# Block attention's pairs interleaved, adaptive sums from the ninth tile on, the first slab split between the input's tiles, one query in another bank

### What does this kernel compute?

```python
for l in range(2):                                   # first block, 16 + 256 tokens, width 1024
    u = rms_norm(h) @ w_in[l]                        # q, k, v of four mixers and the gate logits
    merged = sum_n (branch_n @ w_branch[l, n]) * sigmoid(gates_n)
    h = h + rms_norm(merged @ w_out[l])
    f = conv3(rms_norm(h) @ w_up[l])                 # 2 x 2816 columns
    h = h + rms_norm((gelu(gate) * val) @ w_down[l])
for i in range(2):                                   # second block, 256 tokens
    mod = silu(c) @ ada_w[i] + ada_b[i]              # 9 x 1024 values
    x = x + 0.5 * mod[2] * swiglu(rms_norm(x) * (1 + mod[1]) + mod[0])
    x = x + mod[5] * mixer_i(modulated rms_norm(x))  # i = 0: convolutions, i = 1: pooling and attention
    x = x + 0.5 * mod[8] * swiglu(modulated rms_norm(x))
# with 256 tokens the block attention is causal attention of 8 heads of 64 inside one block:
s = where(dist >= 0, q @ k.T / 8 - slope * dist, -inf)
o = softmax(s) @ v
```

### Which lines change?

Seven edits. (1) The very first slab's high part is made after the fourth input tile on ScalarE and its low part after the fifth on VectorE, where both came after the eighth. (2) The first linear-attention query of each layer goes to bank 6, where it shared bank 0 with its neighbours. (3) In block attention the value slab comes before the scores, and the next pair's query and key slabs stand before this pair's first and second head's output; ScalarE and VectorE follow that order. (4) The modulation's tiles: none in the first nine tiles of the wide feed-forward, and one in each of the first four tiles of the merge. (5) The low parts of two groups of branches are made one latent head earlier. (6) In SwiGLU, the low part issued at tile (1, 0) comes before the first product. (7) The last four slabs of the convolution mixer's output are all split by VectorE.

```diff
@@ -294,6 +294,8 @@
                 return n if name[2] < FZ else (n - 2 * FZ) % 4
+            if name[0] == "bq" and name[2] == 0:
+                return 6
             if name[0] in ("down", "down2"):
@@ -320,7 +322,7 @@
             name = STREAM[n][0]
-            if name[0] in ("up", "gu") and name[2] < 4:
+            if name[0] in ("up", "gu") and name[2] < 4 or name[0:2] == ("mix", 0) and name[2] >= 4:
                 return dve_
@@ -347,7 +349,7 @@
 
-        ADA = {"head": 2, "mla": 2, "merge": 4, "early": 0}
+        ADA = {"head": 2, "mla": 2, "merge": 4, "early": 1}
         ALL, TEXT, SHIFTED = slice(0, T), slice(0, N2), slice(0, N2 + 2)
@@ -863,32 +865,45 @@
...
+            def moba_scores(i):
+
+            def moba_out(i, m):
...
+            def moba():
+                project(("moba", 0, 0), TEXT, (act_, "q", ("M", 0, 0)), [(dve_, "xs_lo", 4, k) for k in range(KD)])
+                project(("moba", 0, 1), TEXT, (act_, "k", ("M", 0, 0)))
+                for i in range(4):
+                    project_tokens(("moba", i, 2), (act_, "v", ("M", 0, i)), QT2)
+                    moba_scores(i)
+                    project(("moba", i, 3), TEXT, (act_, "pu", i))
+                    if i < 3:
+                        project(("moba", i + 1, 0), TEXT, (act_, "q", ("M", 0, i + 1)))
+                    moba_out(i, 0)
+                    if i < 3:
+                        project(("moba", i + 1, 1), TEXT, (act_, "k", ("M", 0, i + 1)))
+                    moba_out(i, 1)
@@ -1031,8 +1045,9 @@
                     act.activation(sq[:, k, :], h[:, k, :], ACT.Square).then_inc(*sig(act_, "sqt", l, k))
+                    if l == 0 and k == 3:
+                        high(0)
                 if l == 0:
-                    high(0)
                     halves(("lat", 0, 0))
@@ -1609,31 +1624,46 @@
...
+            def moba_q(i):
+                copy(("moba", i, 0), "q_a", q_a[:, 0:N2], ("q", ("M", 0, i)), (pe_, "s", ("M", 0, i), 3), 0.125, N2)
+
+            def moba_k(i):
+                copy(("moba", i, 1), "k_a", k_a[:, 0:N2], ("k", ("M", 0, i)), (pe_, "s", ("M", 0, i), 3), 1.0, N2)
+
+            def moba_out(i, m):
...
+            def moba():
+                moba_q(0)
+                moba_k(0)
+                for i in range(4):
+                    un = ("M", 0, i)
+                    halves(("moba", i, 2))
+                    act.wait_ge(*used(("moba", i, 2)))
+                    before("v_a", pe_, "pv", un, 1)
+                    act.activation(v_a[:, 0:2, :], bank[slab_bank(("moba", i, 2))][:, 0:2 * P].rearrange("p (t n) -> p t n", t=2),
+                                   ACT.Copy).then_inc(*sig(act_, "v", un))
+                    halves(("moba", i, 3))
+                    for n in range(4):
+                        act.wait_ge(*at(dve_, "s", un, n))
+                        act.activation(s_sb[:, n, 0:N2], s_sb[:, n, 0:N2], ACT.Exp, scale=-1.0, bias=small[:, MX + n:MX + n + 1],
+                                       accum_out=small[:, SUM + n:SUM + n + 1]).then_inc(*sig(act_, "e", un, n))
+                    act.wait_ge(*used(("moba", i, 3)))
+                    act.activation(pu[:, i, HP:HP + N2], bank[slab_bank(("moba", i, 3))][:, 0:N2], ACT.Copy).then_inc(*sig(act_, "pu", i))
+                    if i < 3:
+                        moba_q(i + 1)
+                    moba_out(i, 0)
+                    if i < 3:
+                        moba_k(i + 1)
+                    moba_out(i, 1)
@@ -1758,7 +1787,8 @@
                         undivided(("top", l), k, par(l, "mix_pre", k), ALL, ALL)
-                    low(0)
+                        if k == 4:
+                            low(0)
                 low_halves("lat", l, 0)
@@ -2075,9 +2105,9 @@
                     for x in range(4):
-                        if hd == 1:
+                        if hd == 0:
                             branch_low(l, 12 + x, br[:, 12 + x, :])
-                        elif hd == 2:
+                        elif hd == 1:
                             branch_low(l, x, br[:, x, :])
@@ -2185,7 +2215,7 @@
                     hidden(j)
-                    if j % 2:
+                    if j % 2 and j > 8:
                         ada(1)
@@ -2282,9 +2312,9 @@
                 divided_slab(0, 1)
+                low_halves("gu", i, 1, 0)
                 hidden(0)
                 divided(3, 4, 5)
-                low_halves("gu", i, 1, 0)
                 divided_slab(1, 0)
@@ -2377,23 +2407,28 @@
                 un = ("M", 0, i)
-                if i:
+                if i == 0:
+                    low_halves("moba", 0, 0)
+                    low_halves("moba", 0, 1)
+                else:
                     dve.wait_ge(*at(pe_, "pt", ("M", 0, i - 1), 1, 1))
-                low_halves("moba", i, 0)
-                low_halves("moba", i, 1)
+                low_halves("moba", i, 2)
                 for n in range(4):
                     dve.wait_ge(*at(pe_, "s", un, n))
                     if n == 0:
                         dve.wait_ge(sems["bias_loaded"], 16 * n_bias)
                     scored(un, n, P, N2)
-                low_halves("moba", i, 2)
                 low_halves("moba", i, 3)
+                if i < 3:
+                    low_halves("moba", i + 1, 0)
                 dve.wait_ge(*at(act_, "e", un, 3))
                 dve.reciprocal(small[:, RC:RC + 4], small[:, SUM:SUM + 4]).then_inc(*sig(dve_, "rc", un))
                 dve.wait_ge(*at(dve_, "rc", un))
                 for n in range(4):
                     dve.tensor_scalar(s_sb[:, n, 0:N2], s_sb[:, n, 0:N2], small[:, RC + n:RC + n + 1], None,
                                       ALU.mult).then_inc(*sig(dve_, "p", un, n))
+                if i < 3:
+                    low_halves("moba", i + 1, 1)
 
@@ -2629,7 +2664,7 @@
                     hidden(cv_sb[:, 2 * (j % 2), :], fs, j, "hid", l, j)
-                    if j % 2 and j > 2:
+                    if j % 2 and j > 8:
                         ada(1)
```

More of the change, by code:

```diff
@@ L864, in conv_mixers @@
                         variance({(1, 2): 0, (1, 3): 1, (2, 3): 2, (3, 3): 3}[j, k])
-            def moba_pair(i):
+            def moba_scores(i):
                 un = ("M", 0, i)
-                ready = [(dve_, "xs_lo", 4, k) for k in range(KD)] if i == 0 else ()
-                project(("moba", i, 0), TEXT, (act_, "q", un), ready)
-                project(("moba", i, 1), TEXT, (act_, "k", un))
                 pe.wait_ge(*at(act_, "k", un))
@@ L875, in moba_pair @@
                     pe.matmul(b[:, 0:N2], q_a[rr, t0:t0 + P], k_a[rr, 0:N2], start=True, stop=True).then_inc(*sig(pe_, "s", un, n))
[L876 to L891, removed]
+            def moba_out(i, m):
+                un = ("M", 0, i)
+                if m == 0:
+                    pe.wait_ge(*at(act_, "v", un))
+                    pe.wait_ge(*at(dve_, "p", un, 3))
+                for kt in range(2):
+                    b = claim(2 + kt, act_, "pt", un, m, kt)
+                    for qt in range(2):
+                        t = pe.transpose(b[:, qt * P:qt * P + P], s_sb[:, 2 * m + qt, kt * P:kt * P + P], ident)
+                    t.then_inc(*sig(pe_, "pt", un, m, kt))
+                b = claim(5, act_, "o2", un, m)
+                for kt in range(2):
+                    pe.wait_ge(*at(act_, "pt", un, m, kt))
+                    t = pe.matmul(b[64 * m:64 * m + 64, 0:N2], v_a[:, kt, 64 * m:64 * m + 64], pt_sb[:, kt, 0:N2],
+                                  start=kt == 0, stop=kt == 1)
+                t.then_inc(*sig(pe_, "pv", un, m))
@@ L903, in tensor_program @@
             norm_gathered(("in2", 4), ("sqx", 4, KD - 1), TEXT)
-            for i in range(4):
-                moba_pair(i)
+            moba()
             for g in range(4):
@@ L1610, in conv_mixers @@
                 mixed_high(0, 3, act_, "ln_silu", 3)
-            def moba_pair(i):
-                un = ("M", 0, i)
[L1614 to L1636, removed]
@@ new lines, in moba_q @@
+            def moba_q(i):
[3 more added lines that the diff above has]
+            def moba_out(i, m):
+                un = ("M", 0, i)
+                for kt in range(2):
+                    act.wait_ge(*at(pe_, "pt", un, m, kt))
+                    if kt == 0:
+                        before("pt", pe_, "pv", un, m)
+                    act.activation(pt_sb[:, kt, 0:N2], bank[2 + kt][:, 0:N2], ACT.Copy).then_inc(*sig(act_, "pt", un, m, kt))
+                act.wait_ge(*at(pe_, "pv", un, m))
+                act.activation(y[64 * m:64 * m + 64, 4 + i, 0:N2], bank[5][64 * m:64 * m + 64, 0:N2],
+                               ACT.Copy).then_inc(*sig(act_, "o2", un, m))
```

### What does the profiler show before the change?

One profiled execution on the slowest core, in us unless ns is written; L12 is line 12 of the kernel. 1 busy time (PEld: TensorE's weight loads), 2 busy tenths in 40 slices (PEclk: granted clock), 3 DMA queues, 4 the chain that ended last, 5 costly groups with the idle time before them and its releaser, 6 DMA issues.

```text
span 2360.8 us, 41899 instructions
## 1 busy us (share of the span) xinstructions
PE 2234.1 (95%) x16820; PEld 2082.6 (88%) x16820; DVE 1498.3 (63%) x2652; ACT 1121.7 (48%) x2056; POOL 791.8 (34%) x735
## 2 busy tenths in 40 slices
PE   7999999899999999999899999998999999888998
PEld 6878679889987787699799899988999999878998
DVE  5865478688767665786898754386644644436543
ACT  5554353555446553534655544324544544445443
POOL 3441122236435531232265144123342333131431
PEclk9999899999999998999999999999999999999999
DMA  6763357546775742577467656643556566444564
GB/s 231 201 195 104 110 197 270 190 157 219 251 230 161 212 136 93 190 260 242 128 230 258 203 175 183 186 135 130 171 187 181 177 188 181 154 134 129 186 182 130
DMA packets 121952, 429.38 MB, mean 182 GB/s; under 512 B 14959, under 2 KB 16927, under 8 KB 121632
## 3 DMA queue, kind: packets, MB, share of 16 engines
q1 hardware_dynamic: 94208, 333.80, 43.8%
q0 software_dynamic: 27408, 91.77, 13.2%
q10 hardware_dynamic: 144, 1.13, 0.1%
HBM read 425.55 MB, written 1.10 MB: 181 GB/s over the span
## 4 chain that ended last, share of the span: by engine, by line
PE 84%; DVE 8%; ACT 4%; issue 2%; POOL 1%; DMA 0%; SPq 0%; DVEq 0%; ACTq 0%; POOLq 0%
PE bank L401 21%; PE bank L403 21%; PE bank L402 21%; PE bank L391 3%; PE bank L489 2%; DVE ring_lo L1675 2%; PE bank L768 1%; PE bank L767 1%; PE bank L766 1%; ACT ring_hi L943 1%; PE bank L466 1%; PE bank L481 1%; DVE u L1663 1%; PE bank L583 1%; PE bank L625 1%
## 5 line engine op out<-in xcount | busy, mean ns | idle before, releaser
L1675 DVE TENSOR_TENSOR ring_lo<-ring,ring_hi 128x1024 fp32r<-128x1024 f32 (+1 forms) x472 | 633.0, 1342 | 507.4 <-ACT ring_hi L943 507.0
L401 PE MATMUL bank<-x_hi,ring_hi 128*128 128x256 f32 (+2 forms) x3008 | 872.6, 290 | 24.8 <-POOL ring_lo L2452 5.9
L402 PE MATMUL bank<-x_lo,ring_hi 128*128 128x256 f32 (+2 forms) x3008 | 863.1, 287 | 0.0
L403 PE MATMUL bank<-x_hi,ring_lo 128*128 128x256 f32 (+2 forms) x3008 | 862.5, 287 | 0.0
L943 ACT ACTIVATE ring_hi<-ring 128x1024 fp32r<-128x1024 f32 (+1 forms) x582 | 600.6, 1035 | 305.7 <-PE bank L403 238.2
L401 PEld LDWEIGHTS bank<-x_hi,ring_hi 128*128 128x128 f32 x3008 | 576.4, 192 | 44.5 <-issue 22.7
L2452 POOL TENSOR_TENSOR ring_lo<-ring,ring_hi 128x1024 fp32r<-128x1024 f32 x152 | 388.4, 2556 | 619.9 <-ACT ring_hi L943 341.4
L403 PEld LDWEIGHTS bank<-x_hi,ring_lo 128*128 128x128 f32 x3008 | 576.9, 192 | 0.0
L402 PEld LDWEIGHTS bank<-x_lo,ring_hi 128*128 128x128 f32 x3008 | 575.2, 191 | 0.2
L403 PE MATMUL bank<-hid_hi,ring_lo 128*128 128x256 f32 (+1 forms) x1056 | 299.4, 283 | 0.0
L401 PE MATMUL bank<-hid_hi,ring_hi 128*128 128x256 f32 (+1 forms) x1056 | 298.2, 282 | 0.0
(11 more groups left out here) (336 smaller groups left out, 3067.0 us busy)
## 6 DMA issues: line engine op xcount, KB each, us to landing
ring<-in_w_gu SPq DMA_DIRECT2D x192, 512.0 KB, 3.5
ada_ring<-in_ada POOLq DMA_DIRECT2D x144, 512.0 KB, 4.9
ring<-in_w_in SPq DMA_DIRECT2D x136, 512.0 KB, 4.3
ring<-in_ffn_up SPq DMA_DIRECT2D x104, 512.0 KB, 3.6
ring<-in_w_down SPq DMA_DIRECT2D x64, 512.0 KB, 3.5
ring<-in_w_branch SPq DMA_DIRECT2D x32, 512.0 KB, 4.0
ring<-in_ffn_down SPq DMA_DIRECT2D x32, 512.0 KB, 4.9
ring<-in_w_down SPq DMA_DIRECT2D x32, 384.0 KB, 3.4
```

What stands on the lines that cost most here:

```text
L401: pe.matmul(b[:, cs], ring_hi[:, i_hi, c0], x1, start=first and k == 0, stop=False)
L402: pe.matmul(b[:, cs], ring_hi[:, i_hi, c0], x2, start=False, stop=False)
L403: m = pe.matmul(b[:, cs], ring_lo[:, i, c0], x1, start=False, stop=last and k == nk - 1)
L1675: dve.tensor_tensor(ring_lo[:, i, 0:cols], ring[:, i, 0:cols], ring_hi[:, n % HIGH, 0:cols].bitcast(f32), ALU.subtract).then_inc(split(n)[ ...
```

### How long did it take before?

| what | before |
|---|---|
| median of three runs | 2359.25 us (2357.33 to 2361.55) |
| the profiled execution's own time | 2362.64 us |
| its span | 2360.8 us |
| mean granted TensorE clock | 0.976 |
| TensorE matmuls, busy | 2234.1 us (95%) |
| VectorE, busy | 1498.3 us (63%) |
| ScalarE, busy | 1121.7 us (48%) |
| GpSimd, busy | 791.8 us (34%) |
| the chain that ended last | TensorE 84%, VectorE 8%, ScalarE 4%, issue 2%, GpSimd 1% |

### What happened to the run time?

Change in run time: -0.23%.

The changed kernel took 2357.34 us (median of 12 runs, 2354.40 to 2361.74); the kernel before, over 12 runs, 2362.4 us. The ratio is 0.9977, 95% interval 0.9967 to 0.9988: faster by 0.23%, about 5 us, where 13 us were forecast. The time lies 2.3 us above the range that was given, 2336 to 2355 us. The forecast was counted from 2359.25 us, the median of three runs; the 12 runs put the kernel before 3 us higher, so the gain fell 8 us short of the forecast and the time lies 11 us above 2346 us.

The account below looks back on a forecast made before the run. TensorE, busy for 95% of the span, was taken as the bound, so its idle gaps counted. Terms 2 + 4 + 5 + 3 + 1 = 15 us, 13 us after waits behind, gave 2346 us, range 2336 to 2355.

Parts of the forecast that it names:

- waits behind them: Over the whole kernel: a little of the 15 us sum is lost to waits that come up behind, leaving 13 us.
- Block attention: Block attention: value projection hides the key's copy (1.9 us), next query's projection the softmax (3.4 us); 3 us net.
- SwiGLU: Later feed-forwards, third tile: three 2 us waits for a low half behind a product and three input tiles mostly go; 5 us.
- The query in bank 6: Linear attention, two layers: the next head's query projection no longer waits 5.4 us for a copy; 4 us counted.
- The modulation's sums: Wide feed-forward: four sums per layer move to the merge, GpSimd's low halves come sooner; 1 us, between 5 lost and 6 gained.
- The first slab: Kernel start: TensorE waits 5.7 us for the low half; with the high half between input tiles about 2 us come back.
- A term counted as nothing: One slab moved from GpSimd to VectorE: counted as nothing.
- The strongest way to the other side: VectorE falls behind in the merge, moved sums cost 10 us, latent attention's maxima are held up; 2365 us, slower given 0.06.

### Why was the prediction wrong?

The prediction was 2346 us, 13 us less than before, as a sum of five terms: 2 us at the first slab, 4 us from the query in another bank, 5 us in the SwiGLUs, 3 us in block attention, 1 us from moving the modulation's sums, less 2 us for waits behind them. Measured were 2357.34 us and a ratio of 0.9977 (0.9967 to 0.9988), about 5 us less. That the kernel came out faster, as forecast, rests on one of the five terms, which was too small.

**The main cause of the measured outcome** is block attention's new order, and nothing else that can be measured. With that edit alone the kernel took 2357.08 us, ratio 0.9975 (0.9963 to 0.9988); with all the other edits and not that one 2364.84 us, ratio 0.9999 (0.9987 to 1.0011).

**Block attention: too small, and right in part of its mechanism.** The forecast was that the value projection hides the key's copy, that the next query's projection covers the softmax, and that the last pair, with one slab less over its softmax, gives back 2 us: 3 us net. A ratio of 0.9975 is 5.9 us of 2359 (2.8 to 8.7 by the interval), and the stage is 7.7 us shorter in the traces. A middle pair went from 21.0 to 19.3 us. Three things were mis-sized.

The softmax was not only covered, it became shorter. From the start of the scores to its end it took 10.5 us in the second pair before and 4.7 us after, because in the old order VectorE waited 2.0 us longer for the load of the scores' bias, and then stood idle 2.7 us for a high part that ScalarE made behind the value slab. In the new order it ends before TensorE is through the two slabs put over it, and even in the last pair, with one slab, TensorE waited 0.7 us and not 2. So, as an estimate from that last pair, the next query's projection saves about 0.7 us in each of the others.

A wait of 1.5 us that the profile lists under "issue" at the same transposes (line 884), in the first pair, belonged to the same cause and was left out of the sum. With it the waits add up: 3.4 + 1.5 + 1.9 us removed, less 0.7 us in the last pair and 0.8 us more on the copies of the transposes (2.4 to 3.2 us), is 5.3 us.

TensorE's clock was put at nothing. In both traces with block attention in its old order the granted clock stood at 0.50, the 1.2 GHz level, for about 3 us of the first pair, right behind its idle time at the transposes, and that pair took 22.6 us against 21.0 for the next; in all six traces with the new order it stood at 1.00 from the first pair's scores to the last pair's transposes. That the idle time was the cause is not shown by a run of its own. With these 1.6 us, 6.9 of the 7.7 us are accounted for.

**SwiGLU: the step that failed.** This was the largest term: at the third tile TensorE waits for a low part that VectorE makes behind a product and three input tiles, so with that low part first, three waits of 2.0 us should mostly go, 5 us. There were four such waits, and none was gained. The low part did come 3.6 us earlier in VectorE's row, but the edit only permutes that row. The next slab's low part comes at its end, 11.9 us in against 12.1 us before, and TensorE waited 2.3 us there, one slab later. With this edit and the query's undone, the old waits returned (6.1 us at the third tiles, 6.1 us on the query's copy) and the kernel took 2354.56 us, ratio 0.9965 (0.9953 to 0.9977), no slower than the changed kernel. What bounds TensorE at a SwiGLU's third and fourth tile is, by these lines, the sum of VectorE's work and not its order.

With that slab's low part given to GpSimd the kernel took 2360.95 us, ratio 0.9978: VectorE's own subtraction beside it grew from 1.22 to 3.36 us, and the wait moved on one more slab. The Trainium skill, page "SBUF — State Buffer", section "Who interferes with whom", says that a VectorE instruction with two SBUF inputs contends with a GpSimd instruction that reads SBUF, that the port pair they share is an exclusive lock, and that the order of issue decides which of the two is blocked. The trace agrees: GpSimd's subtraction ended at 1662.56 us (1660.18 + 2.38), and VectorE's, begun 0.11 us behind it, ended 1.09 us after that.

**The query in bank 6: failed for the same reason.** The forecast was 4 us, as the next head's query projection no longer waits for the copy out of a shared bank. That projection did start earlier, as forecast, but the one behind it takes bank 1, which the key's copy frees, and that copy comes no sooner. A wait of 5.4 us on the query's copy became one of 5.9 us on the key's. With the key in a bank of its own too, the wait went to the next copies and to VectorE's softmax (2.4 us), and the kernel took 2353.86 us, ratio 0.9963 (0.9948 to 0.9978), an interval that overlaps the changed kernel's.

**The modulation's sums: inside the 5 us lost to 6 us gained that I allowed, with 1 us forecast.** The wait on GpSimd's low parts in the first layer's feed-forward fell from 2.9 to 0.5 us, in the second layer's from 3.1 to 2.8 us, where it is 1.6 us with the sums put back. With the sums put back the kernel took 2356.51 us, ratio 0.9969 (0.9957 to 0.9981), no slower.

**The first slab** waited 3.6 us instead of 5.7, the forecast 2 us; by the start of the same instructions in both traces, 1.1 us of it were left at 80 us. It was not run alone.

**A term counted as nothing** is seen in the traces only: from 1625 to 1700 us, around the convolution mixer's output, TensorE's longest wait on VectorE's update of h grew from 1.8 to 4.1 us where the last four slabs' low parts had gone from GpSimd to VectorE, while a 1.8 us wait for the first input part fell to 0.9 us. It was not tried alone.

The strongest way to the other side, VectorE falling behind in the merge, did not come. The range was too narrow because the sum treated five local gains as if each came off the whole time; 2 us were allowed for waits that come up behind, and the SwiGLU and query terms alone, 9 us, came to nothing.

### What carries over to other kernels?

Before a wait is counted as a gain, look one slab further on the engine that causes it: if the next thing it has to deliver comes at the same time as before, the wait moves and keeps its length. Reordering inside a busy engine's row gains nothing at the row's end; reordering TensorE's own work so that independent slabs stand in the gap does, as in block attention, where the wait ahead of the transposes fell from 3.4 us to 0.7. When such an order changes, look also at what the helping engines do inside the chain: there the softmax itself shrank from 10.5 to 4.7 us, as VectorE no longer stood in it for a bias loaded late and a high part made late. Undo edits in groups against the kernel before: one run with a single edit and one with all the others settled here what five local readings had left open. And a stage's idle time can cost more than itself: compare the busy time of the same matmuls too, which here fell by 2.3 us beside 5.4 us of idle time.

### What was not expected of the hardware?

The same kernel's executions differ by more than this change is worth, and the mean granted clock goes with it: the changed kernel took 2361.74 us at 0.973 and 2354.40 us at 0.976; the kernel before, in one series, 2373.3 us at 0.970 and 2360.16 us at 0.976. At the lower of the two levels, 1.2 GHz, the clock counts as 0.5, so by an estimate from these figures 0.003 of the mean is 14 us more at that level (0.003 x 2360 / 0.5), which costs TensorE about half of that where it is the bound, 7 us. The two profiles before and after differ by just that 0.003, which is enough to hide most of the gain: 0.9 us of difference between them against 5 us between the medians.

Part of this falls on stretches that no edit touches. From 865 to 890 us, in the changed kernel and then in the one with the query's and the SwiGLU's edit undone, neither of which acts there (window, us, busy us and instructions of each engine, granted clock, DMA share, GB/s):

```profile
865.00:890.00 25.00, 23.95 (x160) 21.79 (x159) 9.15 (x21) 11.97 (x27) 4.37 (x2) 0.78 0.23 83
```

```profile
865.00:890.00 25.00, 23.95 (x184) 21.97 (x183) 11.80 (x28) 14.70 (x34) 4.74 (x2) 0.93 0.24 86
```

TensorE waited 1.0 us in both, but the granted clock was 0.78 and 0.93, and the changed kernel fell 4.6 us behind the other between 872 and 895 us. So the ends of two traces do not say what an edit is worth.

A subtraction on VectorE that takes 1.22 us took 3.36 to 3.38 us beside one of GpSimd begun 0.10 to 0.11 us before it, in all four SwiGLUs, so handing one such subtraction to GpSimd cost VectorE 2.14 us to save 1.22 us.
